# Filling the experts' slots straight from the tokens' rows, in a two-layer decoder trunk with a mixture of experts

## The chip, the cores and the metric

The kernel runs on one core of one Trainium2 chip, as one program of some 24,000 instructions. The metric is the device time of one execution in microseconds (us). TensorE (PE) does the matmuls and the transposes, VectorE (DVE) and ScalarE (ACT) the element work and the copies out of PSUM, SyncE (SP) issues nearly all transfers, GpSimd (POOL) does little here. Everything is float32.

## What is computed

The program is two layers of a decoder trunk for 320 tokens (256 of a prompt, 64 of eight sample requests), each a token-mixing part followed by a mixture of 32 experts in four routing groups of eight. The change lies in the mixture, of which the reference, shortened, says:

```python
g_sel = argmax(xf @ w_rg + b_rg)                       # the token's routing group, of 4
e_logits = (the 8 expert logits of that group)
top_v, top_i = lax.top_k(e_logits, TOP_K)              # its two experts
gate = g_prob * softmax(top_v)
rows = zeros(...).at[dest].set(xf[tok_s])              # each expert's slots, filled with its tokens' rows
def expert_ffn(args):
    xb, e = args
    return (silu(xb @ w_gate[e]) * (xb @ w_up[e])) @ w_down[e]
out = lax.map(expert_ffn, (rows, block_expert))
y = zeros((t, d)).at[tok_s].add(out[dest] * gate_s)    # back to the tokens, weighted
```

`d` is 1024 and the experts' inner width 512, so each of an expert's three matrices has 2 MB.

## The kernel before

The tokens lie in three **spans** of 128, 128 and 64 (`SPANS`); a tile with tokens on its partitions has three such blocks, `t` = 0 to 2. An expert has 64 slots (`SLOTS`), a routing group 128 member places (`MEMBERS`). The experts of a layer are worked off in eight groups of four (`group(l, g)`, `GE` = 4); two groups make one routing group, `E`.

Ahead of the groups, `stage_out` routes: it makes the tokens' rows `htok` (tokens by 1024, by transposing the normalised activations) and `place`, which holds each token's rank within its routing group and its expert, and its gate. Then the input of the slots is made **in two steps** by matmuls with 0/1 matrices:

1. Per routing group, VectorE compares ranks with a count and gets `member` (tokens by 128 places). `members` on PE multiplies it with `place` into `of_member` (line 1179, 64 columns) and with `htok` into `rows` (line 1183, two halves of 512 columns), three matmuls each, one per span, adding up in PSUM; ScalarE copies all three results to SBUF (`keep_members`).
2. Per group, VectorE compares `of_member` with a count and gets `pick` (128 places by 256 slots). `gather` on PE multiplies each of the eight 128-column chunks of `rows` with it (line 1191, one matmul of 256 columns per chunk) and ScalarE copies the result to `hsel`, the transposed inputs.

`pick` times the gates gives `wpick`, with which the outputs go back to the members (`spread`, `slot_sums`) and on to the tokens (`back`).

A group on PE is, in order: `gate(0)`, the sums of the group before, `up(0)`, the transposes for the way back (and, in an odd group, `members` for the next routing group), `gate(1)`, `turn(0)`, `gather` of the next group's chunks 0 and 1, `up(1)`, chunks 2 and 3, `down(0)`, `turn(1)`, chunks 4 to 7, `down(1)`. `gate`, `up` and `down` run two experts side by side, 64 columns of the array each, on line 1259 (`pairwise`). The order is written out by hand; engines meet through counted semaphores.

The experts' weights come through a ring of eight slots of 2 MB (four pairs). SP waits, half a pair at a time, until PE has used the block that a slot held (`used`), and then issues the next load there (`load_pair`, line 562). So PE cannot run ahead of the transfers, nor these more than the ring ahead of PE.

In the trace a matmul in float32 stands as two records, each with its weight load (PEld); a count of x4 is two matmuls. Helpers give all of an engine's operations of one kind the same line: 1764 is VectorE's `tensor_tensor`, 1409 ScalarE's copy, 653 PE's transpose, 698 the rows of the conditioning weights that PE makes in the first layer only.

Of the kernel before, what the change touches and what calls it, by code (L numbers as in the profile page):

```python
# [35 lines left out]
T = SEQ + NS  # L36
# [118 lines left out]
def trunk(nc, x_rows, c_rows, windows, pool_kv, st_gla, st_ssm, pages, w_ada, pars, w_in, w_out, w_side, w_gate, w_up, w_down, consts,  # L155
          y, k_p, k_s, wv_p, wv_s, sv_p, sv_s, gla_o, ssm_o, cv_o):
    with ExitStack() as ctx:
# [154 lines left out]
        class moe:  # L312
# [9 lines left out]
            pick = big[:, 9104:9360]  # L322
            wpick = big[:, 9360:9616]
            hsel = L3(9616, 8, GE * SLOTS)
            rows = big[:, 11664:12688]
            outs = L3(12688, 2, 1024)
            hid = L3(14736, 2, FE)
            sums = big[:, 15760:16784]
# [79 lines left out]
        def row_root(n):  # L408
# [2 lines left out]

        GROUPS = NE // GE
        HALF = GROUPS // 2
        SPARSE = dict(members=3, members_mm=9, members_kept=9, picks=7, gather_mm=21, gathered_kept=14, weighted_picks=8, spread_turned=8,
                      spread_copied=8, gate_act=16, hidden=16, hidden_turned=16, hidden_kept=16, slot_out_copied=16, slot_sum_mm=16,
                      sums_kept=16, back_mm=32, back_added=32, moe_step=5, last_half=1)
        m = {n: ctx.enter_context(nc.semaphore(n)) for n in SPARSE}
# [230 lines left out]
        def _(pe):  # L648
# [3 lines left out]
            def tr(out, in_):  # L652
                return nc.tensor.transpose(out, in_, ident[0:in_.shape[0], 0:in_.shape[0]])  # L653
# [445 lines left out]
            def stage_out(l):  # L1099
# [60 lines left out]
                pe.wait_ge(sem["rows_kept"], 3 * l + 3)  # L1160
                pe.wait_ge(sem["gates_kept"], 2 * l + 1)
                for t, (t0, n) in enumerate(SPANS):
                    i = tr(PS[0:32, 1, t0:t0 + n], moe.gt[0:n, t, :])
                i.then_inc(sem["gates_turned"], 1)
                next_mods(1)
                members(HALF * l, PS[:, 0, 0:64], 5)
                if l == 0:
                    mod_turn(15)
                pe.wait_ge(sem["gates_kept"], 2 * l + 2)
                if l == 0:  # L1170
                    pe.wait_ge(sem["mods_kept"], 2)
                for part in ((0, 1), (2, 3), (4, 5, 6, 7)):
                    gather(GROUPS * l, part)

            def members(E, where, bank):

                pe.wait_ge(m["members"], E + 1)
                for t, (t0, n) in enumerate(SPANS):
                    i = mm(where, moe.member[0:n, t, :], moe.place[0:n, t, 4:68], start=(t == 0), stop=(t == 2))
                i.then_inc(m["members_mm"], 1)  # L1180
                for h in range(2):
                    for t, (t0, n) in enumerate(SPANS):
                        i = mm(PS[:, bank + h, :], moe.member[0:n, t, :], moe.htok[0:n, t, h * 512:(h + 1) * 512], start=(t == 0), stop=(t == 2))  # L1183
                    i.then_inc(m["members_mm"], 1)

            def gather(G, chunks):

                pe.wait_ge(m["members_kept"], 3 * (G // 2) + (3 if chunks[-1] >= 4 else 2))
                pe.wait_ge(m["picks"], G + 1)
                for k in chunks:  # L1190
                    i = mm(PS[:, k // 2, (k % 2) * 256:(k % 2) * 256 + 256], moe.rows[:, k * 128:(k + 1) * 128], moe.pick, start=True, stop=True)  # L1191
                i.then_inc(m["gather_mm"], 1)

            def slot_sums(G):
# [38 lines left out]
            def group(l, g):  # L1233
# [50 lines left out]
                gate(0)  # L1284
                if prev:
                    slot_sums(G - 1)
                up(0)
                if g % 2 == 0:
                    if prev:
                        back(E - 1)  # L1290
                    pe.wait_ge(m["weighted_picks"], G + 1)
                    for pair in range(2):
                        tr(PS[:, 4, pair * 128:(pair + 1) * 128], M.wpick[:, pair * 128:(pair + 1) * 128])
                    for t, (t0, n) in enumerate(SPANS):
                        i = tr(PS[:, 5, t0:t0 + n], M.member[0:n, t, :])
                    i.then_inc(m["spread_turned"], 1)
                else:
                    pe.wait_ge(m["sums_kept"], 2 * G)
                    pe.wait_ge(m["weighted_picks"], G + 1)
                    for pair in range(2):  # L1300
                        i = tr(PS[:, 7, pair * 128:(pair + 1) * 128], M.wpick[:, pair * 128:(pair + 1) * 128])
                    i.then_inc(m["spread_turned"], 1)
                    if more:
                        pe.wait_ge(m["spread_copied"], G + 1)
                        members(E + 1, PS[:, 7, 256:320], 4)
                gate(1)
                if g % 2 == 0 and prev:
                    pe.wait_ge(m["back_added"], 8 * E)
# [6 lines left out]
                    gather(G + 1, (2, 3))  # L1315

                if g % 2 and more:
                    pe.wait_ge(m["members_kept"], 3 * E + 6)
                pe.wait_ge(m["spread_copied"], G + 1)
                down(0)  # L1320
                if more:
# [79 lines left out]
        def _(act):  # L1401
# [215 lines left out]
            def stage_out(l):  # L1617
                for k in range(KT8):

                    act.wait_ge(sem["proj_ev"], 32 * l + 24 + k + 1)  # L1620
                    square(k)
                row_rsqrt(2 * l + 1)
                ada = iter(range(12, 16)) if l == 0 else iter(())

                def next_mods(count):
                    for n in itertools.islice(ada, count):
                        keep_mod_rows(n)

                next_mods(2)
                shift_chunks(2 * l + 1, l, 24)  # L1630
                act.wait_ge(sem["router_mm"], l + 1)
                copy(moe.logT, PS[:, 2, 0:T]).then_inc(sem["logits_kept"], 1)

                def keep_rows(t):
                    n, bank = SPANS[t][1], (5, 0, 5)[t]
                    act.wait_ge(sem["rows_turned"], 3 * l + t + 1)
                    copy(moe.htok[0:n, t, :].rearrange("p (a n) -> p a n", a=2), PS[0:n, bank:bank + 2, :]).then_inc(sem["rows_kept"], 1)

                act.wait_ge(sem["route_args"], 3 * l + 1)
                f(moe.gx, moe.gx, ACT.Exp).then_inc(sem["route_exps"], 1)  # L1640
                keep_rows(0)
                act.wait_ge(sem["route_args"], 3 * l + 3)
                f(moe.e8, moe.e8, ACT.Exp).then_inc(sem["route_exps"], 1)
                keep_rows(1)
                next_mods(1)
                keep_rows(2)
                next_mods(1)
                keep_members(HALF * l, PS[:, 0, 0:64], 5)
                keep_gathered(GROUPS * l)

            def keep_members(E, where, bank):
                act.wait_ge(m["members_mm"], 3 * E + 1)
                copy(moe.of_member, where).then_inc(m["members_kept"], 1)
                for h in range(2):
                    act.wait_ge(m["members_mm"], 3 * E + 2 + h)
                    copy(moe.rows[:, h * 512:(h + 1) * 512], PS[:, bank + h, :]).then_inc(m["members_kept"], 1)

            def keep_gathered(G):
                for half in range(2):
# [4 lines left out]
            def group(l, g):  # L1664
                M, G = moe, GROUPS * l + g
                pairs = 6 * NE * l + 6 * GE * g

                act.wait_ge(used, pairs + 4)
                if G:
                    act.wait_ge(m["hidden"], 2 * G - 1)  # L1670
# [3 lines left out]
                    copy(M.back, PS[:, 5, 0:T])  # L1674
                copy(M.spread.rearrange("p a n -> p (a n)"), PS[:, 7 if g % 2 else 4, 0:256]).then_inc(m["spread_copied"], 1)
                if g % 2 and g < GROUPS - 1:
                    keep_members(HALF * l + g // 2 + 1, PS[:, 7, 256:320], 4)
                act.wait_ge(used, pairs + 12)
                if G:
                    act.wait_ge(m["hidden"], 2 * G)  # L1680
# [74 lines left out]
        def _(dve):  # L1755
# [451 lines left out]
            def stage_out(l):  # L2207
# [61 lines left out]
                for n, t in ((128, slice(0, 2)), (64, slice(2, 3))):  # L2269
                    c(tt(Mo.ranks[0:n, t, :], Mo.ranks[0:n, t, :],  # L2270
                         PS[0:n, 4, 36 * t.start:36 * t.stop].rearrange("p (t n) -> p t n", n=36), A_))
                members(l, 0)
                dve.wait_ge(sem["ranks_mm"], 2 * l + 2)
                c(V.tensor_reduce(Mo.km[:, 0:1], PS[:, 2, 4:36], AX.X, ALU.max))
# [3 lines left out]
                c(tt(Mo.km[:, 0:1], Mo.km[:, 0:1], Mo.km[:, 1:2], ALU.max))  # L2278
                V.tensor_copy(crowded[:, :], Mo.km[:, 0:1]).then_inc(sem["crowd_known"], 1)
                dve.wait_ge(sem["gates_turned"], l + 1)  # L2280
                V.tensor_copy(Mo.gT[0:32, :], PS[0:32, 1, 0:T]).then_inc(sem["gates_kept"], 1)
                picks(l, 0)
                if l == 0:
                    dve.wait_ge(sem["mod_mm"], 3)
                    V.tensor_copy(mods[1][:, 0:16, :], turned_mods(3)).then_inc(sem["mods_kept"], 1)
# [1 line left out]
            def members(l, e):  # L2287
# [3 lines left out]
                    dve.wait_ge(m["spread_turned"], 2 * E - 1)  # L2291
                tt(moe.member, spread(K("iota"), 1, 3), spread(moe.ranks[:, :, e], 2, MEMBERS), ALU.is_equal).then_inc(m["members"], 1)

            def by_slot(t):
                return t.rearrange("p (e s) -> p e s", e=GE)

            def picks(l, g):

                G = GROUPS * l + g
                if G:  # L2300
                    dve.wait_ge(m["gather_mm"], 3 * G)
                dve.wait_ge(m["members_kept"], 3 * (G // 2) + 1)
                tt(by_slot(moe.pick), spread(K("iota")[:, 0:SLOTS], 1, GE), spread(moe.of_member[:, g * GE:g * GE + GE], 2, SLOTS),
                   ALU.is_equal).then_inc(m["picks"], 1)

# [19 lines left out]

            def group(l, g):
                Mo, G, E, more = moe, GROUPS * l + g, HALF * l + g // 2, g < GROUPS - 1
                dve.wait_ge(m["picks"], G + 1)
                if G:
                    dve.wait_ge(m["spread_turned"], G)  # L2330
                tt(by_slot(Mo.wpick), by_slot(Mo.pick), spread(Mo.of_member[:, 32 + g * GE:32 + g * GE + GE], 2, SLOTS),
                   M_).then_inc(m["weighted_picks"], 1)
                dve.wait_ge(m["weighted_picks"], G + 1)
                if g % 2 == 0:
                    picks(l, g + 1)
                elif more:
                    members(l, g // 2 + 1)
# [314 lines left out]
```

## Time and profile before

| | us |
|---|---|
| median of three runs (1673.45 to 1676.61) | 1674.96 |
| the profiled execution, its own time | 1675.15 |
| its span, from the first to the last instruction | 1673.4 |
| PE busy within the span | 1573.3 |
| VectorE busy | 504.7 |
| ScalarE busy | 352.3 |

The two stretches of the groups run from 384.3 to 843.9 us (first layer) and from 1197.3 to 1657.8 us (second layer). A row of the table of stretches gives: from and to, length, then busy time and number of instructions of PE, weight loads, VectorE, ScalarE and GpSimd, then the granted clock of TensorE as a share, the share of the transfer engines in use and the GB/s they moved. A row of a timeline gives start, length, engine, line, operation, output and inputs with their tile of the array (rows*columns) and shape, the count, and in brackets the idle time of the engine before it and what ended it.

### The profile page before, as it was taken

How to read it: one execution, taken by the hardware profiler on the slowest of the kernel's cores; microseconds unless marked ns; L12 is line 12 of the kernel's file. 1: busy time of each engine (PE TensorE's matmuls, PEld its weight loads, DVE VectorE, ACT ScalarE, POOL GpSimd, SP SyncE). 2: the span in 40 equal slices, each digit the busy share in tenths (PEclk: the TensorE clock that was granted, in tenths of full speed). 3: DMA queues.
4: the chain of work that ended last, by engine and by line, in shares of the span. 5: the costliest groups of instructions: out<-in, count | busy, mean ns of one | idle time of the engine just before them, and what ended most of it. 6: DMA issues, size and time to landing. Idle time of an engine off the chain costs nothing.

```text
span 1673.4 us, 24105 instructions
## 1 busy us (share of the span) xinstructions
PE 1573.3 (94%) x9944; PEld 772.9 (46%) x9944; DVE 504.7 (30%) x1213; ACT 352.3 (21%) x709; POOL 33.6 (2%) x54
## 2 busy tenths in 40 slices
PE   5999898999999999999899998989999999999986
PEld 3676555563333333333257665546433333333322
DVE  2353666650001010011045547765300100100113
ACT  2121254431111111011032114533311011011101
POOL 2000100010000000000000000001000000000000
PEclk9999998999999999999999999999999999999999
DMA  9984699998999999999997558996799999999993
GB/s 388 418 330 160 232 349 380 358 419 362 420 419 420 419 420 419 420 419 421 416 371 289 205 209 304 379 380 248 292 420 419 421 419 420 419 421 419 419 421 153
DMA packets 116264, 611.56 MB, mean 365 GB/s; under 512 B 13361, under 2 KB 15538, under 8 KB 53298
## 3 DMA queue, kind: packets, MB, share of 16 engines
q1 hardware_dynamic: 113442, 597.87, 89.3%
q0 software_dynamic: 2704, 12.03, 1.8%
q8 instruction: 84, 1.38, 0.3%
q14 instruction: 34, 0.28, 0.0%
HBM read 604.04 MB, written 5.81 MB: 364 GB/s over the span
## 4 chain that ended last, share of the span: by engine, by line
PE 75%; DMA 11%; DVE 7%; SPq 3%; ACT 2%; issue 1%; DVEq 0%; POOL 0%; ACTq 0%
PE PS L1259 34%; PE PS L752 10%; DMA big<-in_w_gate 5%; DMA ring<-in_w_down 3%; PE PS L1191 3%; PE PS L653 3%; PE PS L1183 3%; PE PS L1199 3%; SPq L546 2%; PE PS L1119 2%; PE PS L698 2%; PE PS L1223 2%; DVE big L1764 2%; DMA ring<-in_w_ada 2%; PE PS L967 1%
## 5 line engine op out<-in xcount | busy, mean ns | idle before, releaser
L1259 PE MATMUL PS<-ring,big 128*64 128x512 f32 x2304 | 510.9, 595 | 16.3 <-DMA ring<-in_w_down 6.9
L1259 PEld LDWEIGHTS PS<-ring,big 128*64 128x64 f32 x2304 | 162.2, 137 | 335.0 <-issue 334.5
L1409 ACT ACTIVATE big<-PS 128x1024 f32<-128x1024 f32 (+5 forms) x226 | 133.2, 612 | 751.5 <-PE PS L1259 326.0
L752 PE MATMUL PS<-mT,ring 128*128 128x320 f32 x768 | 218.4, 437 | 0.0
L1764 DVE TENSOR_TENSOR big<-big,PS 128x512 f32<-128x512 f32 (+4 forms) x60 | 38.0, 633 | 454.4 <-PE PS L1259 352.6
L1259 PE MATMUL PS<-cst,big 128*64 128x512 f32 x384 | 170.4, 594 | 3.9 <-DMA big<-in_w_gate 3.9
L1259 PE MATMUL PS<-big 128*64 128x512 f32 x384 | 170.3, 595 | 0.0
L752 PEld LDWEIGHTS PS<-mT,ring 128*128 128x128 f32 x768 | 143.0, 191 | 57.7 <-issue 3.1
L1259 PEld LDWEIGHTS PS<-cst,big 128*64 128x64 f32 x384 | 50.5, 136 | 69.3 <-issue 69.2
L2315 DVE COPY big<-PS 128x512 f32<-128x512 f32 x16 | 11.1, 692 | 211.9 <-PE PS L1199 211.9
L1259 PEld LDWEIGHTS PS<-big 128*64 128x64 f32 x384 | 50.9, 137 | 43.5 <-issue 43.5
L698 PE MATMUL PS<-ring,cT 128*32 128x128 f32 x1536 | 51.1, 290 | 19.4 <-DMA ring<-in_w_ada 16.5
L653 PE MATMUL PS<-cst,big 128*128 128x128 f32 (+2 forms) x384 | 66.9, 288 | 0.6 <-DVE big L1764 0.3
L653 PEld LDWEIGHTS PS<-cst,big 128*128 128x128 f32 (+2 forms) x384 | 42.5, 142 | 47.9 <-issue 44.1
L1191 PE MATMUL PS<-big 128*128 128x256 f32 x256 | 64.1, 386 | 0.4 <-issue 0.4
L1405 ACT ACTIVATE big<-PS 128x512 f32<-128x512 f32 x32 | 19.1, 597 | 204.6 <-PE PS L1259 204.6
L698 PEld LDWEIGHTS PS<-ring,cT 128*32 128x32 f32 x1536 | 44.5, 117 | 28.1 <-issue 27.7
L1191 PEld LDWEIGHTS PS<-big 128*128 128x128 f32 x256 | 45.1, 190 | 17.1 <-issue 12.7
L1199 PE MATMUL PS<-big 128*128 128x512 f32 x112 | 51.8, 605 | 0.0
L1183 PE MATMUL PS<-big 128*128 128x512 f32 (+1 forms) x96 | 48.0, 626 | 0.0
L1406 ACT ACTIVATE big<-big 128x576 f32<-128x576 f32 (+1 forms) x48 | 33.1, 689 | 49.5 <-DVE big L2189 36.5
L967 PE MATMUL PS<-ring,big 128*32 128x512 f32 x256 | 33.3, 640 | 9.4 <-DMA ring<-in_pool_kv 9.4
(309 smaller groups left out, 1390.8 us busy)
## 6 DMA issues: line engine op xcount, KB each, us to landing
ring<-in_w_up SPq DMA_DIRECT2D x128, 1024.0 KB, 23.0
ring<-in_w_down SPq DMA_DIRECT2D x92, 1024.0 KB, 26.1
ring<-in_pool_kv SPq DMA_DIRECT2D x256, 256.0 KB, 7.5
ring<-in_w_gate SPq DMA_DIRECT2D x64, 1024.0 KB, 22.8
ring<-in_w_ada SPq DMA_DIRECT2D x48, 1024.0 KB, 14.8
cst<-in_w_gate SPq DMA_DIRECT2D x32, 1024.0 KB, 20.4
big<-in_w_gate SPq DMA_DIRECT2D x32, 1024.0 KB, 22.5
ring<-in_w_in SPq DMA_DIRECT2D x24, 1024.0 KB, 6.0
```

The costliest lines, as they stand in the source:

```text
L546: sp.dma_start(ring3(page_slot(b, x), PAGES // 2)[:, j, :], src).then_inc(pages_full[x], 16)
L653: return nc.tensor.transpose(out, in_, ident[0:in_.shape[0], 0:in_.shape[0]])
L698: i = mm(PS[32 * g:32 * g + 32, bank, 0:128], cT[:, k, :], ring3(s, 8)[:, k, 128 * g:128 * g + 128], start=(k == 0), stop=(k == 7))
L752: i = mm(PS[:, c % 2, 0:T], in_block(j)[:, k, m * 128:(m + 1) * 128], mT[:, k, :], start=(k == 0), stop=(k == 7))
L967: mm(PS[32 * g:32 * g + 32, 1, 0:NC].rearrange("p (j n) -> p j n", j=NU), Q.qC[:, b, c, :], ring3(page_slot(b, g // 2), 8)[:, NU * (g % 2) ...
L1119: i = mm(PS[:, 4 + c % 4, 0:T], ring3(slot, 8)[:, 4 * j + x, mc * 128:(mc + 1) * 128], mT[:, k, :], start=(x == 0), stop=(x == 3))
L1183: i = mm(PS[:, bank + h, :], moe.member[0:n, t, :], moe.htok[0:n, t, h * 512:(h + 1) * 512], start=(t == 0), stop=(t == 2))
L1191: i = mm(PS[:, k // 2, (k % 2) * 256:(k % 2) * 256 + 256], moe.rows[:, k * 128:(k + 1) * 128], moe.pick, start=True, stop=True)
L1199: i = mm(PS[:, 6 + h, :], moe.spread[:, pair, :], moe.outs[:, pair, h * 512:(h + 1) * 512], start=(pair == 0), stop=(pair == 1))
L1259: i = mm(PS[SLOTS * x:SLOTS * x + SLOTS, out_bank + half, :], stationary(k, x), w, start=(k == 0), stop=(k == steps - 1))
L1409: return nc.scalar.activation(out, in_, ACT.Copy)
L1764: return V.tensor_tensor(out, a, b, op)
```

## The change

`members` now makes `of_member` alone; the two 512-column products, `rows` and ScalarE's two copies of it are gone. VectorE makes a second 0/1 matrix per group, `pick_tokens` (tokens by 256 slots, one comparison per span), from the tokens' own ranks, and `gather` multiplies each chunk of `htok` with it: three matmuls per chunk that add up in PSUM, over the spans of 128, 128 and 64 tokens. `of_member`, `pick` and `wpick` stay for the way back; the first routing group's `members` and the first `pick` of a layer move from ahead of the groups to within group 0. The transposed gates take another PSUM bank.

```diff
-            rows = big[:, 11664:12688]
+            pick_tokens = L3(11664, 3, GE * SLOTS)
...
-                members(HALF * l, PS[:, 0, 0:64], 5)
+                gather(GROUPS * l, (0, 1))
                 if l == 0:
                     mod_turn(15)
+                gather(GROUPS * l, (2, 3))
...
-                for part in ((0, 1), (2, 3), (4, 5, 6, 7)):
-                    gather(GROUPS * l, part)
+                gather(GROUPS * l, (4, 5, 6, 7))
...
-                for h in range(2):
+            def gather(G, chunks):
+
+                pe.wait_ge(m["picks"], 2 * G + 1)
+                for k in chunks:
                     for t, (t0, n) in enumerate(SPANS):
-                        i = mm(PS[:, bank + h, :], moe.member[0:n, t, :], moe.htok[0:n, t, h * 512:(h + 1) * 512], start=(t == 0), stop=(t == 2))
-                    i.then_inc(m["members_mm"], 1)
-
-            def gather(G, chunks):
-
-                pe.wait_ge(m["members_kept"], 3 * (G // 2) + (3 if chunks[-1] >= 4 else 2))
-                pe.wait_ge(m["picks"], G + 1)
-                for k in chunks:
-                    i = mm(PS[:, k // 2, (k % 2) * 256:(k % 2) * 256 + 256], moe.rows[:, k * 128:(k + 1) * 128], moe.pick, start=True, stop=True)
+                        i = mm(PS[:, k // 2, (k % 2) * 256:(k % 2) * 256 + 256], moe.htok[0:n, t, k * 128:(k + 1) * 128], moe.pick_tokens[0:n, t, :],
+                               start=(t == 0), stop=(t == 2))
                 i.then_inc(m["gather_mm"], 1)
...
                 if prev:
                     slot_sums(G - 1)
+                else:
+                    members(E)
                 up(0)
...
-                for h in range(2):
-                    act.wait_ge(m["members_mm"], 3 * E + 2 + h)
-                    copy(moe.rows[:, h * 512:(h + 1) * 512], PS[:, bank + h, :]).then_inc(m["members_kept"], 1)
...
+            def token_picks(l, g):
 
                 G = GROUPS * l + g
                 if G:
                     dve.wait_ge(m["gather_mm"], 3 * G)
-                dve.wait_ge(m["members_kept"], 3 * (G // 2) + 1)
+                for t in range(3):
+                    i = tt(by_slot(moe.pick_tokens[:, t, :]), spread(K("iota")[:, 0:SLOTS], 1, GE),
+                           spread(moe.ranks[:, t, 4 + g * GE:4 + g * GE + GE], 2, SLOTS), ALU.is_equal)
+                i.then_inc(m["picks"], 1)
...
                 dve.wait_ge(m["weighted_picks"], G + 1)
+                if more:
+                    token_picks(l, g + 1)
```

On PE, from the end of the routing to the first group of the first layer, in a row; before (653 is a transpose, 1179 and 1183 are `members`, 1191 is `gather`):

```order
L698 MATMUL PS<-ring,cT 32x128 x32
L653 MATMUL PS<-cst,big 128x128
L1179 MATMUL PS<-big 128x64 x3
L1183 MATMUL PS<-big 128x512 x6
L653 MATMUL PS<-cst,big 128x128
L1191 MATMUL PS<-big 128x256 x8
```

And now (1187 is `gather`):

```order
L698 MATMUL PS<-ring,cT 32x128 x32
L653 MATMUL PS<-cst,big 128x128
L1187 MATMUL PS<-big 128x256 x6
L653 MATMUL PS<-cst,big 128x128
L1187 MATMUL PS<-big 128x256 x18
```

Three matmuls of 64 columns, six of 512 and eight of 256 have become 24 of 256.

On PE in an odd group, from the transposes after `up(0)` to the gather of chunks 2 and 3; before (the cut row stands for the other matmuls of `gate(1)`):

```order
L653 MATMUL PS<-cst,big 128x128 x2
L1179 MATMUL PS<-big 128x64 x3
L1183 MATMUL PS<-big 128x512 x6
L1259 MATMUL PS<-cst,big 64x512
...
L653 MATMUL PS<-cst,big 128x128 x4
L1191 MATMUL PS<-big 128x256 x2
L1259 MATMUL PS<-ring,big 64x512 x16
L1191 MATMUL PS<-big 128x256 x2
```

And now (1256 is `pairwise`):

```order
L653 MATMUL PS<-cst,big 128x128 x2
L1179 MATMUL PS<-big 128x64 x3
L1256 MATMUL PS<-cst,big 64x512
...
L653 MATMUL PS<-cst,big 128x128 x4
L1187 MATMUL PS<-big 128x256 x6
L1256 MATMUL PS<-ring,big 64x512 x16
L1187 MATMUL PS<-big 128x256 x6
```

The six matmuls of 512 columns are gone from the odd groups; the gathers, which every group but the last has for its successor, go from 2, 2 and 4 matmuls to 6, 6 and 12.

## Rows read from the trace of the kernel before

**Rows 1.** The page's slices of the span: transfer engines' busy tenths.

```profile
DMA  9984699998999999999997558996799999999993
```

**Rows 2.** Table of stretches, first layer's groups: the part before 767 us.

```profile
424.90:767.00 342.10, 340.30 (x1458) 126.34 (x1458) 33.69 (x62) 42.29 (x65) 0.00 (x0) 1.00 1.01 420
```

**Rows 3.** The chain that ended last: the same place, two groups apart.

```profile
424.97 13.88 PE PS L1259 x64
...
539.70 13.88 PE PS L1259 x64
```

**Rows 4.** PE by line over the groups: first layer, second layer; idle time last.

```profile
L1259 PE MATMUL PS<-ring,big 128*64 128x512 f32 x1152 | 255.4, 595 | 8.2 <-DMA ring<-in_w_down 3.4 <-DMA ring<-in_w_gate 2.7 <-DMA ring<-in_w_up 2.1
L1259 PE MATMUL PS<-cst,big 128*64 128x512 f32 x192 | 85.1, 594 | 1.6 <-DMA big<-in_w_gate 1.6
...
L1259 PE MATMUL PS<-ring,big 128*64 128x512 f32 x1152 | 255.5, 595 | 8.1 <-DMA ring<-in_w_down 3.4 <-DMA ring<-in_w_gate 2.7 <-DMA ring<-in_w_up 2.0
L1259 PE MATMUL PS<-cst,big 128*64 128x512 f32 x192 | 85.3, 594 | 2.2 <-DMA big<-in_w_gate 2.2
```

**Rows 5.** Timeline of PE: the three gathers of one group, and what follows each.

```profile
464.75 1.03 PE L1191 MATMUL PS<-big 128*128 128x256 f32 x4
465.71 7.09 PE L1259 MATMUL PS<-ring,big 128*64 128x512 f32 x32
472.73 1.13 PE L1191 MATMUL PS<-big 128*128 128x256 f32 x4
473.79 7.09 PE L1259 MATMUL PS<-ring,big 128*64 128x512 f32 x32
...
481.30 1.89 PE L1191 MATMUL PS<-big 128*128 128x256 f32 x8
483.12 7.09 PE L1259 MATMUL PS<-ring,big 128*64 128x512 f32 x32
```

**Rows 6.** Timeline of PE: `members` in an odd group, and what follows.

```profile
450.35 1.02 PE L1179 MATMUL PS<-big 128*128 128x64 f32 x6 [0.47 <-ACT big L1409]
451.30 6.00 PE L1183 MATMUL PS<-big 128*128 128x512 f32 x12
457.23 0.64 PE L1259 MATMUL PS<-cst,big 128*64 128x512 f32 x1
```

**Rows 7.** Timeline of weight loads: one half of a `members`, 512 columns per matmul.

```profile
566.56 0.19 PEld L1183 LDWEIGHTS PS<-big 128*128 128x128 f32 x1 [0.24 <-issue]
566.99 0.19 PEld L1183 LDWEIGHTS PS<-big 128*128 128x128 f32 x1 [0.24 <-issue]
567.94 0.29 PEld L1183 LDWEIGHTS PS<-big 64*128 64x128 f32 x2 [0.76 <-issue]
568.99 0.30 PEld L1183 LDWEIGHTS PS<-big 128*128 128x128 f32 x2 [0.76 <-issue]
```

**Rows 8.** The same view early on: a 64-row matmul of 256 columns (line 888).

```profile
108.81 0.29 PEld L888 LDWEIGHTS PS<-ring,cst 64*128 64x128 f32 x2 [0.76 <-issue]
109.44 0.30 PEld L891 LDWEIGHTS PS<-ring 128*128 128x128 f32 x2 [0.33 <-issue]
```

**Rows 9.** Timelines of PE and VectorE ahead of the groups: first, then second layer.

```profile
370.53 0.56 DVE L1764 TENSOR_TENSOR big<-cst,big 128x384 f32<-128x384 f32 x1
...
373.15 0.92 PE L1179 MATMUL PS<-big 128*128 128x64 f32 x6
...
379.94 0.33 PE L653 MATMUL PS<-cst,big 128*128 128x128 f32 x1
...
384.34 0.64 PE L1259 MATMUL PS<-cst,big 128*64 128x512 f32 x1
...
1186.07 0.56 DVE L1764 TENSOR_TENSOR big<-cst,big 128x384 f32<-128x384 f32 x1
...
1197.29 0.64 PE L1259 MATMUL PS<-cst,big 128*64 128x512 f32 x1
```

**Rows 10.** Timeline of VectorE: the first `pick`, one comparison of 256 columns.

```profile
374.37 0.42 DVE L1764 TENSOR_TENSOR big<-cst,big 128x256 f32<-128x256 f32 x1 [1.83 <-ACT big L1409]
```

More of the change, by code:

```diff
@@ L413, in trunk @@
         HALF = GROUPS // 2
-        SPARSE = dict(members=3, members_mm=9, members_kept=9, picks=7, gather_mm=21, gathered_kept=14, weighted_picks=8, spread_turned=8,
+        SPARSE = dict(members=3, members_mm=4, members_kept=4, picks=15, gather_mm=21, gathered_kept=14, weighted_picks=8, spread_turned=8,
                       spread_copied=8, gate_act=16, hidden=16, hidden_turned=16, hidden_kept=16, slot_out_copied=16, slot_sum_mm=16,
@@ L1162, in stage_out @@
                 for t, (t0, n) in enumerate(SPANS):
-                    i = tr(PS[0:32, 1, t0:t0 + n], moe.gt[0:n, t, :])
+                    i = tr(PS[0:32, 5, t0:t0 + n], moe.gt[0:n, t, :])
                 i.then_inc(sem["gates_turned"], 1)
                 next_mods(1)
-                members(HALF * l, PS[:, 0, 0:64], 5)
+                gather(GROUPS * l, (0, 1))
                 if l == 0:
                     mod_turn(15)
+                gather(GROUPS * l, (2, 3))
                 pe.wait_ge(sem["gates_kept"], 2 * l + 2)
@@ L1171, in stage_out, with members @@
                     pe.wait_ge(sem["mods_kept"], 2)
-                for part in ((0, 1), (2, 3), (4, 5, 6, 7)):
-                    gather(GROUPS * l, part)
-            def members(E, where, bank):
+                gather(GROUPS * l, (4, 5, 6, 7))
+            def members(E):
                 pe.wait_ge(m["members"], E + 1)
                 for t, (t0, n) in enumerate(SPANS):
-                    i = mm(where, moe.member[0:n, t, :], moe.place[0:n, t, 4:68], start=(t == 0), stop=(t == 2))
+                    i = mm(PS[:, 7, 256:320], moe.member[0:n, t, :], moe.place[0:n, t, 4:68], start=(t == 0), stop=(t == 2))
                 i.then_inc(m["members_mm"], 1)
-                for h in range(2):
+            def gather(G, chunks):
+                pe.wait_ge(m["picks"], 2 * G + 1)
+                for k in chunks:
                     for t, (t0, n) in enumerate(SPANS):
-                        i = mm(PS[:, bank + h, :], moe.member[0:n, t, :], moe.htok[0:n, t, h * 512:(h + 1) * 512], start=(t == 0), stop=(t == 2))
-                    i.then_inc(m["members_mm"], 1)
-            def gather(G, chunks):
-                pe.wait_ge(m["members_kept"], 3 * (G // 2) + (3 if chunks[-1] >= 4 else 2))
-                pe.wait_ge(m["picks"], G + 1)
-                for k in chunks:
-                    i = mm(PS[:, k // 2, (k % 2) * 256:(k % 2) * 256 + 256], moe.rows[:, k * 128:(k + 1) * 128], moe.pick, start=True, stop=True)
+                        i = mm(PS[:, k // 2, (k % 2) * 256:(k % 2) * 256 + 256], moe.htok[0:n, t, k * 128:(k + 1) * 128], moe.pick_tokens[0:n, t, :],
+                               start=(t == 0), stop=(t == 2))
                 i.then_inc(m["gather_mm"], 1)
@@ L1304, in group @@
                         pe.wait_ge(m["spread_copied"], G + 1)
-                        members(E + 1, PS[:, 7, 256:320], 4)
+                        members(E + 1)
                 gate(1)
@@ L1317, in group @@
                 if g % 2 and more:
-                    pe.wait_ge(m["members_kept"], 3 * E + 6)
+                    pe.wait_ge(m["members_kept"], E + 2)
                 pe.wait_ge(m["spread_copied"], G + 1)
@@ L1647, in stage_out, with keep_members @@
                 next_mods(1)
-                keep_members(HALF * l, PS[:, 0, 0:64], 5)
                 keep_gathered(GROUPS * l)
-            def keep_members(E, where, bank):
-                act.wait_ge(m["members_mm"], 3 * E + 1)
-                copy(moe.of_member, where).then_inc(m["members_kept"], 1)
-                for h in range(2):
-                    act.wait_ge(m["members_mm"], 3 * E + 2 + h)
-                    copy(moe.rows[:, h * 512:(h + 1) * 512], PS[:, bank + h, :]).then_inc(m["members_kept"], 1)
+            def keep_members(E):
+                act.wait_ge(m["members_mm"], E + 1)
+                copy(moe.of_member, PS[:, 7, 256:320]).then_inc(m["members_kept"], 1)
             def keep_gathered(G):
@@ L1666, in group @@
                 pairs = 6 * NE * l + 6 * GE * g
+                if g == 0:
+                    keep_members(HALF * l)
                 act.wait_ge(used, pairs + 4)
@@ L1676, in group @@
                 if g % 2 and g < GROUPS - 1:
-                    keep_members(HALF * l + g // 2 + 1, PS[:, 7, 256:320], 4)
+                    keep_members(HALF * l + g // 2 + 1)
                 act.wait_ge(used, pairs + 12)
@@ L2271, in stage_out @@
                          PS[0:n, 4, 36 * t.start:36 * t.stop].rearrange("p (t n) -> p t n", n=36), A_))
+                token_picks(l, 0)
                 members(l, 0)
@@ L2280, in stage_out @@
                 dve.wait_ge(sem["gates_turned"], l + 1)
-                V.tensor_copy(Mo.gT[0:32, :], PS[0:32, 1, 0:T]).then_inc(sem["gates_kept"], 1)
-                picks(l, 0)
+                V.tensor_copy(Mo.gT[0:32, :], PS[0:32, 5, 0:T]).then_inc(sem["gates_kept"], 1)
                 if l == 0:
@@ L2292, in members @@
                 tt(moe.member, spread(K("iota"), 1, 3), spread(moe.ranks[:, :, e], 2, MEMBERS), ALU.is_equal).then_inc(m["members"], 1)
+            def token_picks(l, g):
+                G = GROUPS * l + g
+                if G:
+                    dve.wait_ge(m["gather_mm"], 3 * G)
+                for t in range(3):
+                    i = tt(by_slot(moe.pick_tokens[:, t, :]), spread(K("iota")[:, 0:SLOTS], 1, GE),
+                           spread(moe.ranks[:, t, 4 + g * GE:4 + g * GE + GE], 2, SLOTS), ALU.is_equal)
+                i.then_inc(m["picks"], 1)
             def by_slot(t):
@@ L2297, in picks @@
             def picks(l, g):
-                G = GROUPS * l + g
-                if G:
-                    dve.wait_ge(m["gather_mm"], 3 * G)
-                dve.wait_ge(m["members_kept"], 3 * (G // 2) + 1)
+                dve.wait_ge(m["members_kept"], HALF * l + g // 2 + 1)
                 tt(by_slot(moe.pick), spread(K("iota")[:, 0:SLOTS], 1, GE), spread(moe.of_member[:, g * GE:g * GE + GE], 2, SLOTS),
@@ L2327, in group @@
                 Mo, G, E, more = moe, GROUPS * l + g, HALF * l + g // 2, g < GROUPS - 1
-                dve.wait_ge(m["picks"], G + 1)
+                if g == 0:
+                    picks(l, 0)
+                dve.wait_ge(m["picks"], 2 * G + 2)
                 if G:
```

## The prediction

> **What bounds the kernel now.** I began with the page's slices of the span: the transfer engines show nine tenths in every slice from the groups' second slice to their end [rows 1]. So I asked next for the table of stretches over the first layer's groups. It shows two limits at once: from 424.9 to 767 us the transfers run at 420 GB/s with a share of 1.01, and PE is busy for 340.30 of 342.10 us at a granted clock of 1.00 [rows 2]. Which one is ahead is a matter of rates. Eight experts are 8 x 3 x 2.097 MB = 50.3 MB, which takes 119.8 us at 420 GB/s. In the chain that ended last, PE does the same eight experts (two groups) from 424.97 to 539.70, in 114.7 us [rows 3]. PE is the faster one by 5.1 us per two groups; it lives on the four pairs that the ring held at the start, eats them up, and waits for transfers only after 767 us, near the end. PE by line gives all of that waiting: 8.2 + 1.6 = 9.8 us in the first layer, 8.1 + 2.2 = 10.3 us in the second [rows 4]. That is the whole slack: every us that the change puts on PE in the groups beyond about 10 us per layer lengthens the kernel by a us, and PE becomes the only bound.
>
> **The gathers in the groups.** A group's gathers take, from the start of each to the start of what follows, 465.71 - 464.75 = 0.96, 473.79 - 472.73 = 1.06 and 483.12 - 481.30 = 1.82 us: 3.84 us for 8 matmuls [rows 5]. Two matmuls more (1.82 against 0.96) cost 0.86 us, so one costs 0.43 us, two passes of 0.215. After the change a chunk needs three of them: 1.29 us of passes. But the third has 64 rows, and the trace shows what that does. In `members`, which walks the same three spans, weight loads of 128 rows follow each other 0.43 us apart (one pass of 512 columns) and hide behind the pass; the load of 64 rows starts 0.95 us after the one before it, PEld having stood idle for 0.76 us, and the next of 128 rows comes 1.05 us later, again after 0.76 us idle [rows 7]. The 64-row matmul should need two passes, 0.86 us, so a change of tile costs 0.19 us, going out. Going in costs the same: half a `members` takes 5.93 / 2 = 2.97 us (457.23 - 451.30) [rows 6], six passes of 0.43 are 2.58, and 0.39 is left for two changes. That the price is one of the change and not of the columns shows early in the program, where a 64-row matmul of 256 columns takes 109.44 - 108.81 = 0.63 us, or 0.43 + 0.20 [rows 8]. So I take 1.29 + 0.39 = 1.68 us per chunk. Eight chunks are 13.4 us, 13.5 with the 0.1 us by which the second gather, coming from a weights' matmul, starts dearer than the first (1.06 against 0.96). That is 9.7 us more than 3.84, and seven groups of a layer gather for their successor: **+67.9 us** per layer.
>
> **What a rule would make of it.** The Trainium skill, page "TensorE: Matmul & The Clock Gate", section "Step-by-step: what each phase is for", says that PE pulls weight loads ahead of running matmuls, so that the next weights load while the current ones work; by that alone a chunk would cost 1.29 us (the third rival below). The 0.76 us of idle weight loading at each change here speak against it [rows 7].
>
> **What is taken off PE in the groups.** The 512-column products of three odd groups per layer, 5.93 us each [rows 6]: **-17.8 us**. `of_member` of the first routing group now stands in group 0, between two weights' matmuls: 451.30 - 450.35 = 0.95 us [rows 6], about **+1.0 us**. PE then needs 67.9 - 17.8 + 1.0 = 51.1 us more per layer. Per two groups that is 2 x 9.7 - 5.9 = 13.5 us against 5.1 us of room, so the transfers now run ahead from the start, the ring stays full, and the waits of [rows 4] go: **-9.8** and **-10.3 us**. What remains is +41.3 and +40.8 us.
>
> **Ahead of the groups.** First layer: from the first `members` to the first weights' matmul, 373.15 to 384.34, stand 11.2 us [rows 9]. In their place come 13.4 us of gather and one transpose of 0.3 us [rows 9]; the three comparisons that they wait for (0.42 us each [rows 10]) begin where the one for `member` began, at 370.53 [rows 9], and end at about 371.8, before PE arrives: 373.15 + 13.8 = 386.95, **+2.7 us**. Second layer: VectorE's comparison for `member` starts at 1186.07 [rows 9]; three comparisons take its place, 1.3 us, so the gather runs from about 1187.4 to 1200.8, against 1197.29 [rows 9]: **+3.5 us**. The chain that goes (ScalarE's copy, then `pick`) saves nothing, since it ran beside the six 512-column matmuls.
>
> **The rest at nothing.** VectorE gets 1.3 us of comparisons per group, but is busy for 33.69 of 342.10 us [rows 2]; `token_picks` waits for the last gather of the group at hand, which PE does one `down(1)` and most of a group before the next gather. Behind it in VectorE's queue stand the next `pick` or `member`, the sums and the product `hidden`, all wanted a block of weights' matmuls (473.79 - 465.71, less the gather: 7 us [rows 5]) or more later; without that cover the price is the second rival's. ScalarE loses two copies per routing group that nobody waits for any longer. In group 0 a short copy and two comparisons of 0.42 us [rows 10] have the whole of `up(0)`, another such block, before the transposes want them. SP issues the same transfers in the same order.
>
> **The sum.** First layer 41.3 + 2.7 = 44.0, second 40.8 + 3.5 = 44.3, together 88.3 us. On the profiled execution's 1675.15 us that is 1763.5; the median of the runs lies 0.2 us lower. I forecast **1763 us**. The one unknown is the chunk, of which there are 64 per layer, 128 in all, so that 0.01 us in it is 1.3 us in the time. Its lower end is 1.62 (drain partly hidden in passes half as long: -8 us, and 2 us more if the short stops within the last transfer-bound blocks go too), its upper end 1.80 (both passes of the 64-row matmul paying: +15 us): 1753 to 1779.
>
> **Rivals.** (1) *Not slower: the transfers set the end.* The place is the steady part, where transfers are as full as PE [rows 2]: if PE's new work lay behind the stream, only the first release of a slot would count, and with free changes of tile that moves by -0.5 and +0.4 us (8 x 1.29 = 10.3 us of gather in place of 13.4 in the two sums above): 1675. It decides as long as PE gains less than 5.1 us per two groups; even free changes of tile add 2 x 6.9 - 5.9 = 7.9, and the forecast adds 13.5. Two in 100. (2) *VectorE becomes the wait:* `token_picks` waits in VectorE's queue for a gather that is now longer and holds up what follows. If its 1.3 us lay on PE's path in each of 16 groups: 1763 + 20 = 1784. For it speaks only the strict queue, against it VectorE's tenth of use [rows 2]. Four in 100. (3) *Changes of tile cost nothing:* 16 more matmuls of 0.43 are 6.9 us per group; 48.2 - 17.8 + 1.0 = 31.4 less 9.8 and 10.3, and -0.5 and +0.4 ahead of the groups: +42.6, 1718. For it speaks that weight loads of one shape do hide; against it [rows 7, 8]. Six in 100. (4) *One of the two changes hides:* 128 x 0.19 = 24 us less, 1739; against it, that both cost the same in [rows 7]. Six in 100.
>
> **How the numbers follow.** The forecast's own range, 1753 to 1779, has 78 in 100; the four rivals have 18, and 4 lie elsewhere above. For eight in ten the range must take in a little of the neighbours: 1745 to 1783. Faster or slower counts from 0.2% on, 3.3 us, about what a measurement of this kernel can tell from no change: all but the first rival are slower by far more, so 0.97 slower, 0.02 same, 0.01 faster.
>
> **What would show it.** After the change: a chunk of the gather at 1.68 us in the timeline (1.29 if rival 3 is right, 1.5 for rival 4); weight loads idle before and after each 64-row load; 16 gathers of 13.4 to 13.5 us; no waits of the weights' matmuls for transfers in either layer; the transfers' share below 1 in the groups (the same 32 x 6.29 MB less the ring's 16.8, 184 MB, in 500 us instead of 459); two groups 114.7 + 13.5 = 128 us apart; the first weights' matmul 2.7 and 3.5 us later after the same routing. The forecast falls if two groups stay under 120 us, or if PE is seen waiting for VectorE ahead of a gather.

## The result, and the profile after

The changed kernel takes 1756.05 us (median of four runs, 1752.81 to 1757.36) against 1675.78 us for the kernel before on the same chip: a ratio of 1.0475, 95% interval 1.0456 to 1.0493, or 80 us more. The forecast was 1763, with a range of 1745 to 1783.

The page, engines' busy time and two rows of the slices of the span:

```profile
PE 1674.4 (95%) x10360; PEld 834.7 (48%) x10360; DVE 520.9 (30%) x1261; ACT 344.1 (20%) x693; POOL 33.6 (2%) x54
...
DMA  9974799989999999999797559988699999999990
GB/s 392 417 280 148 257 372 384 360 352 411 408 404 396 387 405 367 416 403 363 306 358 281 217 195 341 381 308 351 272 408 408 402 377 400 410 377 404 404 376 36
```

PE is busy for 101 us more than before, while the span is 82.2 us longer (1755.6 against 1673.4): some of PE's new work went into time in which it had waited. The steady 420 GB/s of the groups [rows 2] is now an uneven 363 to 416 in the first layer, until its last loads.

PE's waits over the first layer's groups and what follows them (columns: who waited for what, us in total, times, the longest):

```profile
PE PS L729 <- ACT mT L1405: 2.8, 1, 2.8
PE PS L1179 <- ACT big L1408: 1.4, 3, 0.5
PE PS L1212 <- ACT big L1408: 0.7, 1, 0.7
```

No weights' matmul waits for a transfer any longer; the 9.8 and 10.3 us of [rows 4] are gone in both layers. The chain that ended last, same place as [rows 3]:

```profile
441.86 13.88 PE PS L1256 x64
...
569.54 13.88 PE PS L1256 x64
```

Two groups take 127.7 us instead of 114.7, and 119.8 is what the transfers need. PE is the bound from the first group on. The timeline of PE shows where the 13 us are, in the three gathers of a group (as [rows 5]):

```profile
475.70 3.34 PE L1187 MATMUL PS<-big 128*128 128x256 f32 x12
478.97 7.09 PE L1256 MATMUL PS<-ring,big 128*64 128x512 f32 x32
485.99 3.44 PE L1187 MATMUL PS<-big 128*128 128x256 f32 x12
489.36 7.09 PE L1256 MATMUL PS<-ring,big 128*64 128x512 f32 x32
...
496.87 6.71 PE L1187 MATMUL PS<-big 128*128 128x256 f32 x24
503.52 7.09 PE L1256 MATMUL PS<-ring,big 128*64 128x512 f32 x32
```

From start to start 3.27, 3.37 and 6.65 us: 13.29 us where 3.84 were. The weight loads of the first of these gathers, with the idle time of the weight path in brackets:

```profile
475.59 0.73 PEld L1187 LDWEIGHTS PS<-big 128*128 128x128 f32 x4
476.66 0.29 PEld L1187 LDWEIGHTS PS<-big 64*128 64x128 f32 x2 [0.33 <-issue]
477.28 0.73 PEld L1187 LDWEIGHTS PS<-big 128*128 128x128 f32 x4 [0.33 <-issue]
478.34 0.29 PEld L1187 LDWEIGHTS PS<-big 64*128 64x128 f32 x2 [0.33 <-issue]
478.97 0.20 PEld L1256 LDWEIGHTS PS<-ring,big 128*64 128x64 f32 x4 [0.33 <-issue]
```

The four 128-row loads of a chunk hide behind passes; ahead of each 64-row pair, and behind it, the path stands idle for 0.33 us. From one chunk's first load to the next one's it is 477.28 - 475.59 = 1.69 us, and 1.69 again.

Ahead of the groups (as [rows 9]; first layer, then second):

```profile
377.21 3.34 PE L1187 MATMUL PS<-big 128*128 128x256 f32 x12
...
390.67 0.64 PE L1256 MATMUL PS<-cst,big 128*64 128x512 f32 x1
...
1227.83 1.56 DVE L1761 TENSOR_TENSOR big<-cst,big 128x256 f32<-128x256 f32 x4
...
1242.47 0.64 PE L1256 MATMUL PS<-cst,big 128*64 128x512 f32 x1
```

In the first layer 13.46 us stand from the first gather to the first weights' matmul, where 11.19 stood: +2.3. In the second, 14.64 from VectorE's first comparison, where 11.22 stood: +3.4. The groups end at 888.22 and 1740.04 us in the chain: they are 497.55 and 497.57 us long, against 459.53 and 460.46 (ends at 843.87 and 1657.75), so +38.0 and +37.1. These four make 80.8 us; the span's other 1.4 lie outside the change (the first layer's routing starts 4.1 us later, the stretch between the layers' groups is 2.6 us shorter).

### The profile page after: what moved, and what is told of

Read it like the earlier page. It is cut to its first block, busy times and chain, and to the rows that moved or that the text cites. A ratio compares the mean times of both kernels' runs of the same rounds, so it can differ in the third digit from the quotient of the medians.

```text
span 1755.6 us, 24916 instructions
## 1 busy us (share of the span) xinstructions
PE 1674.4 (95%) x10360; PEld 834.7 (48%) x10360; DVE 520.9 (30%) x1261; ACT 344.1 (20%) x693; POOL 33.6 (2%) x54
## 4 chain that ended last, share of the span: by engine, by line
PE 83%; DVE 7%; DMA 4%; ACT 2%; SPq 2%; issue 1%; POOL 0%; DVEq 0%; ACTq 0%; POOLq 0%
PE PS L1256 38%; PE PS L1187 12%; PE PS L752 10%; DMA ring<-in_pool_kv 4%; PE PS L1196 3%; PE PS L653 3%; PE PS L698 2%; SPq L546 2%; PE PS L1119 2%; DVE big L1761 2%; PE PS L1220 2%; PE PS L1094 1%; PE PS L967 1%; PE PS L953 1%; DMA ring<-in_w_ada 1%
## 5 line engine op out<-in xcount | busy, mean ns | idle before, releaser
L1408 ACT ACTIVATE big<-PS 128x1024 f32<-128x1024 f32 (+5 forms) x210 | 125.2, 612 | 860.4 <-PE PS L1256 386.0
L1187 PE MATMUL PS<-big 128*128 128x256 f32 (+1 forms) x768 | 216.0, 409 | 0.4 <-DVE big L1761 0.4
L1187 PEld LDWEIGHTS PS<-big 128*128 128x128 f32 (+1 forms) x768 | 124.6, 188 | 88.5 <-issue 81.3
L1761 DVE TENSOR_TENSOR big<-cst,big 128x256 f32<-128x256 f32 (+1 forms) x72 | 27.4, 436 | 244.0 <-PE PS L1187 198.0
L698 PE MATMUL PS<-ring,cT 128*32 128x128 f32 x1536 | 53.1, 297 | 17.8 <-DMA ring<-in_w_ada 15.6
L967 PE MATMUL PS<-ring,big 128*32 128x512 f32 x256 | 33.6, 645 | 11.4 <-DMA ring<-in_pool_kv 11.2
## 6 DMA issues: line engine op xcount, KB each, us to landing
big<-in_w_gate SPq DMA_DIRECT2D x32, 1024.0 KB, 11.7
```

The source lines that it names most:

```text
L698: i = mm(PS[32 * g:32 * g + 32, bank, 0:128], cT[:, k, :], ring3(s, 8)[:, k, 128 * g:128 * g + 128], start=(k == 0), stop=(k == 7))
L967: mm(PS[32 * g:32 * g + 32, 1, 0:NC].rearrange("p (j n) -> p j n", j=NU), Q.qC[:, b, c, :], ring3(page_slot(b, g // 2), 8)[:, NU * (g % 2) ...
L1408: return nc.scalar.activation(out, in_, ACT.Copy)
L1761: return V.tensor_tensor(out, a, b, op)
```

## The experiments

Three theories. **A**, the forecast's: PE's work in the groups has a room of about 10 us per layer, set by the transfers, and counts in full beyond it; of the new work, a part is the change between tiles of 128 and of 64 rows. **B**: the price lies in the 24 matmuls and their weight loads, whatever their rows. **C**: one limit alone counts, PE with slope one, or the transfers. Each ratio below is to the kernel before on the same chip, whose median was 1675.4 us beside four of the kernels (the third span over 128 rows, the third span left out, the products dropped alone, half of the matmuls twice) and 1674.6 beside the other four.

**The third span walked over 128 rows.** The ranks of the empty rows are set to 1000, so they pick nothing.

```diff
-                        i = mm(PS[...], moe.htok[0:n, t, k * 128:(k + 1) * 128], moe.pick_tokens[0:n, t, :],
+                        i = mm(PS[...], moe.htok[:, t, k * 128:(k + 1) * 128], moe.pick_tokens[:, t, :],
...
+                c(V.memset(Mo.ranks[64:128, 2, :], 1000.0))
                 token_picks(l, 0)
```

> The changed kernel with the third span walked over all 128 rows (ranks of its empty rows set to 1000, so that these rows pick nothing): the same 24 matmuls per gather, but no change of tile between them. If the change of tile costs what the prediction takes (0.39 to 0.40 us per chunk), a group's gathers fall from 13.29 to about 10.7 us, those ahead of the groups from 13.5 to about 10.5 each, and the time from 1756 to 1714 us (1708 to 1720). If the price lies in the number of matmuls and weight loads and not in the change of tile, it stays at 1756.

Measured: 1716.5 us (1716.1 to 1719.6), ratio 1.0258 [1.0229, 1.0287]: 39.5 us less than the changed kernel, with the same number of matmuls. Its timeline of weight loads, one gather of two chunks:

```profile
477.19 2.46 PEld L1187 LDWEIGHTS PS<-big 128*128 128x128 f32 x12 [0.81 <-issue]
479.98 0.20 PEld L1256 LDWEIGHTS PS<-ring,big 128*64 128x64 f32 x4 [0.33 <-issue]
```

The twelve loads run without a gap and the gather takes 2.79 us instead of 3.37. B falls: with as many matmuls and weight loads, half of the price is gone. In the chain two groups are 122.6 us apart (433.64 to 556.25), 5.08 less than in the changed kernel. 32 changes of tile stood in the two groups' gathers; six are left, at the way out of each gather to the weights' tiles. 5.08 / 26 = **0.195 us per change**.

**The order of the spans turned in every second chunk.**

```diff
-                for k in chunks:
-                    for t, (t0, n) in enumerate(SPANS):
+                for c, k in enumerate(chunks):
+                    spans = (2, 0, 1) if c % 2 else (0, 1, 2)
+                    for t in spans:
...
-                               start=(t == 0), stop=(t == 2))
+                               start=(t == spans[0]), stop=(t == spans[2]))
```

> The changed kernel with the spans of every second chunk of a gather taken in the order 64 rows first, then 128 and 128: the same 24 matmuls, the same sums, half the changes of tile. If each change costs 0.19 to 0.2 us wherever it stands, a group's gathers fall from 13.29 to about 12.0 us and the time from 1756 to about 1736 (1732 to 1740). If only one direction of the change cost anything, or if the 64-row matmul itself were the dear one, it would stay within 5 us of 1756.

Measured: 1743.0 us (1740.0 to 1748.5), ratio 1.0393 [1.0361, 1.0425]: 13 us less than the changed kernel, not 20. The miss is in the counting, as the timeline of PE shows:

```profile
470.19 3.15 PE L1189 MATMUL PS<-big 128*128 128x256 f32 x12
473.26 7.09 PE L1258 MATMUL PS<-ring,big 128*64 128x512 f32 x32
480.28 3.25 PE L1189 MATMUL PS<-big 128*128 128x256 f32 x12
483.46 7.09 PE L1258 MATMUL PS<-ring,big 128*64 128x512 f32 x32
...
490.97 6.13 PE L1189 MATMUL PS<-big 128*128 128x256 f32 x24
497.03 7.09 PE L1258 MATMUL PS<-ring,big 128*64 128x512 f32 x32
```

3.07, 3.18 and 6.06 us are 12.31 per group, 0.98 less than 13.29. A gather that ends on a 128-row tile still changes on its way to the weights' tiles of 64 columns, which I had taken as free. With it the changes go from 4, 4 and 8 to 3, 3 and 5, five fewer, and 0.98 / 5 is 0.196. In the chain two groups are 125.74 us apart (436.34 to 562.08), 1.95 less than 127.69, for ten changes: 0.195 again.

**The third span left out of the gather.**

```diff
-                    for t, (t0, n) in enumerate(SPANS):
+                    for t, (t0, n) in enumerate(SPANS[0:2]):
...
-                               start=(t == 0), stop=(t == 2))
+                               start=(t == 0), stop=(t == 1))
```

> The changed kernel with the third span left out of the gather (the sample tokens' rows don't reach the slots, so this part of the computation is missing): 16 matmuls per group and no change of tile, about 7.2 us per group. In the groups PE then has 3.4 x 7 - 17.8 + 1.0 = 7 us more per layer than the kernel before, less than its 10 us of waiting. If the transfers set the end below that point, the groups are as long as the transfers allow and only the earlier start shows: 3.8 and 2.9 us, 1669 us, with waits for transfers back at the end of each layer. If PE alone counts with slope one, the time is 1756 - 14 x 6.1 - 2 x 6.2 = 1658.

Measured: 1667.6 us (1664.0 to 1673.5), ratio 0.9962 [0.9937, 0.9987]. Close to the 1669 of the room, 10 us above slope one. The groups of the first layer are as long as in the kernel before (382.69 to 842.0, 459.3 us), though a group's gathers take 7.29 us instead of 3.84; a wait for transfers is back:

```profile
PE PS L1256 <- DMA ring<-in_w_down: 3.4, 3, 1.4
```

**The 512-column products dropped alone, from the kernel before.**

```diff
+                if E % HALF:
+                    i.then_inc(m["members_mm"], 3)
+                    return
                 i.then_inc(m["members_mm"], 1)
                 for h in range(2):
...
-                    copy(moe.rows[:, h * 512:(h + 1) * 512], PS[:, bank + h, :]).then_inc(m["members_kept"], 1)
+                    src = moe.htok[:, 0, h * 512:(h + 1) * 512] if E % HALF else PS[:, bank + h, :]
+                    copy(moe.rows[:, h * 512:(h + 1) * 512], src).then_inc(m["members_kept"], 1)
```

> The kernel before, with the 512-column products of members kept for the first routing group of a layer only; for the others ScalarE copies rows of the first span in their place (so three of four routing groups compute on wrong rows). It takes 5.93 us off PE in three groups per layer and nothing else: one part of the change alone. If the transfers set the end while PE is ahead, this gains nothing: 1676 (1673 to 1679), and PE's waits for transfers grow by 17.8 us per layer. If PE is the bound already, 1676 - 35.6 = 1640.

Measured: 1674.7 us (1672.2 to 1679.5), ratio 1.0000 [0.9985, 1.0015]. What the change takes away was worth nothing where it stood. Its waits of PE, first layer:

```profile
PE PS L1262 <- DMA ring<-in_w_down: 7.6, 9, 1.4
PE PS L1262 <- DMA big<-in_w_gate: 7.1, 7, 1.3
PE PS L1262 <- DMA ring<-in_w_gate: 5.3, 4, 1.3
PE PS L1262 <- DMA ring<-in_w_up: 3.4, 3, 1.3
...
PE PS L1262 <- DMA big<-in_w_down: 0.9, 1, 0.9
```

24.3 us in all instead of 9.8: the 17.8 us taken off PE came back as waits for transfers, all but some 3.

**More PE work in the kernel before: half, then all of a group's gather matmuls issued twice.** No tile changes and no waits are added; in the first of the two the count of 2 holds for odd `k` only.

```diff
                 for k in chunks:
-                    i = mm(PS[...], moe.rows[:, k * 128:(k + 1) * 128], moe.pick, start=True, stop=True)
+                    for _ in range(2 if G % GROUPS else 1):
+                        i = mm(PS[...], moe.rows[:, k * 128:(k + 1) * 128], moe.pick, start=True, stop=True)
```

> The kernel before, with every second matmul of the gathers in the groups issued twice with the same result: 4 x 0.43 = 1.72 us more PE per group, 12.0 us per layer, without any change of tile and without new waits. The room is 9.8 and 10.3 us of waits and 1.5 to 2 us of short stops: if the cost is PE's work less that room, the time rises by 0 to 4 us, 1676 to 1680, and PE's waits for transfers are nearly gone. If each us on PE counts, 1676 + 24 = 1700.

> The kernel before, with every matmul of the gathers in the groups issued twice: 3.44 us more PE per group, 24.1 us per layer, twice the run that stayed at the time of before. If PE's room is 9.8 and 10.3 us of waits and 1.5 to 2 us of short stops, what lies beyond it counts in full: 12.3 to 12.7 us per layer, 1675.4 + 25 = 1700 (1697 to 1704), with no waits for transfers left. If the transfers still set the end, 1675; if each us counts, 1723.

Measured: 1675.8 us (1674.6 to 1679.7), ratio 1.0003 [0.9987, 1.0019], for the half; 1700.7 us (1697.2 to 1703.5), ratio 1.0152 [1.0121, 1.0183], for all. The first 24 us on PE (12.0 per layer) cost nothing, the next 24 cost 25: a bend, at the place where the room ends. C falls: PE's work neither counted from the first us on nor counted for nothing throughout. The table of stretches, the half first and then all, from 767 us on:

```profile
767.00:845.00 78.00, 77.30 (x336) 28.66 (x333) 12.65 (x24) 10.12 (x13) 0.00 (x0) 1.00 1.00 411
```

```profile
767.00:845.00 78.00, 78.00 (x352) 29.51 (x348) 8.32 (x16) 9.42 (x13) 0.00 (x0) 1.00 0.89 365
```

With the half PE has almost no gap left and the transfers are still full; with all of it the transfers have begun to stand idle (0.89, 365 GB/s).

**The dropped products put back into the changed kernel, read by nobody.**

```diff
                 i.then_inc(m["members_mm"], 1)
+                for h in range(2):
+                    for t, (t0, n) in enumerate(SPANS):
+                        mm(PS[:, 4 + h, :], moe.member[0:n, t, :], moe.htok[0:n, t, h * 512:(h + 1) * 512], start=(t == 0), stop=(t == 2))
```

> The changed kernel with the six 512-column products of members made as well, for all four routing groups of a layer, and read by nobody: 5.93 us more PE, eight times. If PE is now the only bound, each us counts: 1756 + 47 = 1803 (1800 to 1806). If some of PE's time in the changed kernel is still a wait for transfers, less.

Measured: 1805.4 us (1802.6 to 1807.5), ratio 1.0772 [1.0738, 1.0806]: 49 us more than the changed kernel for eight times 5.93 = 47.4 us. The same six matmuls that were worth nothing in the kernel before are worth their full length here.

**An attempt at a faster kernel: the first slots' second half made within the first gate, in the kernel before.** If the transfers set the end there, an earlier first release of the ring should help. ScalarE's two copies move with the matmuls.

```diff
-                for part in ((0, 1), (2, 3), (4, 5, 6, 7)):
+                for part in ((0, 1), (2, 3)):
                     gather(GROUPS * l, part)
...
+                        if not prev and at is GATE_AT and pair == 0 and k == 4:
+                            member_rows(5, 1)
+                            gather(G, (4, 5, 6, 7))
                         if at is GATE_AT and pair == 0 and k in (0, 4):
...
```

> The kernel before, with the second half of the first group's inputs (rows of columns 512 to 1023, and the gather of chunks 4 to 7) made in the middle of the first gate instead of ahead of it, in both layers. PE does the same work and stands idle for some 2 us more per layer, but the first four steps of the gate, and with them the first release of ring slots, come 3.4 and 2.7 us earlier. If the transfers set the end in the kernel before, that is what the groups' end gains: 1675.4 - 6 = 1669 to 1670. If the transfers were not standing idle ahead of that release, or PE's order counts, it stays at 1675 or above.

Measured: 1681.2 us (1677.3 to 1686.2), ratio 1.0030 [1.0010, 1.0049]: slower. The first loads after the ring was full, on SP's queue:

```profile
388.17 0.33 SPq L562 DMA_DIRECT2D cst<-in_w_down  x1
388.54 0.43 SPq L562 DMA_DIRECT2D big<-in_w_down  x1
398.59 0.33 SPq L562 DMA_DIRECT2D cst<-in_w_down  x1
398.96 0.43 SPq L562 DMA_DIRECT2D big<-in_w_down  x1
```

The first pair of loads starts 11.7 us after the first `members` matmul (376.46) where it was 14.9 us; but the second pair comes 10.4 us behind the first, and was 3.4 us behind it. The second release waits for the moved work and its two copies. The first pair of loads lasts 5 us, and then there is nothing to fetch:

```profile
393.20:398.60 5.40, 4.29 (x21) 1.48 (x21) 0.42 (x1) 2.31 (x3) 0.00 (x0) 1.00 0.29 121
```

The transfers' share is 0.29 over these 5.4 us. An estimate from these rows: loads can follow without a break from 398.59, 22.1 us after the first `members` matmul, with 5 us of loading already done, as if they had begun at 17.1 us; in the kernel before they began at 14.9, so this is 2.2 us later. Counted from the same matmul, the groups end 2.1 us later in the first layer (472.86 against 470.72 us) and 1.9 us later in the second (472.86 against 470.99), 4.0 of the 4.6 us between the two profiled spans. I had priced the first release and not the second. No version tried here beats the kernel before with the whole computation in it.

## Why the prediction was right, and where its terms were off

**The bound and its room.** This carried the forecast, and five runs bear it out on both sides of the bend: 17.8 us less PE work per layer gave nothing, 12.0 more gave nothing, 24.1 more gave 25 us in two layers, 7 us more left the groups at 459.3 us, and in the changed kernel a us on PE is a us. The room was a little larger than the sum took: the prediction called the listed waits of 9.8 and 10.3 us the whole slack, and allowed up to 2 us more, for short stops within the last, transfer-bound blocks, at the lower end of its range only. Groups of +38.0 and +37.1 us are made up as 7 x (13.29 - 3.84) = 66.2, less 17.8, plus 0.95 for the `members` in group 0, less the waits of 9.8 and 10.3, which makes 39.5 and 39.0; the 1.5 and 1.9 us left are those stops, which the sum set at zero. The trace of the kernel before has them:

```profile
777.58 3.65 PE L1259 MATMUL PS<-ring,big 128*64 128x512 f32 x16 [1.32 <-DMA ring<-in_w_gate]
782.57 3.65 PE L1259 MATMUL PS<-ring,big 128*64 128x512 f32 x16 [1.34 <-DMA ring<-in_w_gate]
```

These half-blocks start 4.99 us apart, where a half-block takes 3.51 without a wait (half of 473.79 to 480.81, or 7.02 us, for 32): the stop costs 1.48 us and is listed with 1.34. In the first layer's last group the same matmuls, from the block ahead of its first gate to line 1206 (now 1203), take 61.98 us before (769.07 to 831.05) and 50.57 now (824.84 to 875.41): 11.4 us of room, 1.6 more than listed.

**The chunk.** Taken at 1.68 us, measured at 1.69. The mis-sized term is the gather made of it: 13.5 us per group were taken, 13.29 measured. The way into a gather was added once (0.1 us); in the trace the first weight loads of two of the three gathers run under the transposes ahead of them, so that the way in saves 0.1 us there instead. Over 14 groups that is 3 of the 7 us by which the forecast lies too high; the short stops are the other half.

**The change of tile.** The size read from [rows 7, 8], 0.19 to 0.20 us per change in either direction, is shown twice, by 26 changes and by ten taken away, each at 0.195. That settles the third and the fourth rival. Without them the change still costs 41 us (1716.5 against 1675.4), since 24 matmuls of 0.43 us are simply more PE work than 8 and half of a `members`. The Trainium skill, page "TensorEngine Tiling (Array Packing)", section "Key Properties", says that changing the tiling mode, and not merely the tile, drains TensorE. The weight path that stands idle for 0.33 us on both sides of each 64-row pair agrees with it, and 0.195 us is what the change costs here. The Trainium skill, page "TensorE: Matmul & The Clock Gate", section "Step-by-step: what each phase is for", says that weight loads are pulled ahead of running matmuls. The traces agree within one shape of tile, as the twelve loads without a gap show in the run over 128 rows, and not across a change, where the 0.33 us stand.

**Ahead of the groups.** Forecast +2.7 and +3.5 us, measured +2.3 and +3.4. (The prediction's own difference, 386.95 - 384.34, is +2.6.)

**The rest.** VectorE's three comparisons per group delay nobody: no PE wait for VectorE stands in the groups' waits, so the second rival did not come. The first rival needed less than 5.1 us more per two groups; it was 13.0.

## What to carry to other kernels

When two resources look full at once, divide each one's work by its own rate over one period of the loop: the difference says which one is ahead, here PE by 5.1 us per two groups. The room is not that difference times the periods (4 x 5.1 = 20.4 us per layer here) but what the faster one really waits: PE lived on what the ring held until 767 us and waited 11.4 us in the first layer after that. Work put on the faster one was free up to its room and cost its full length beyond; work taken off it was worth nothing. Price a matmul by its passes and by what its neighbours look like: a last block with half the rows costs two changes of tile, and padding it with rows that select nothing took 39.5 of the 80 us back here. A product made once and used twice (`rows`, for two groups) was cheaper here than two direct ones: per two groups 5.93 + 2 x 3.84 = 13.6 us of PE against 2 x 13.29 = 26.6, or 21.5 without the changes of tile.

## What I had not expected

Leaving a gather from a full 128-row, 128-column tile to the weights' tiles of 64 columns costs the same 0.195 us as a change of rows: turning the order of the spans saved five changes per group and not eight. And an earlier first release of the ring made the kernel slower by 0.3%, since the second release, which had to follow within the 5 us that the first pair of loads lasts, came later.
